# Index projection of a fused two-block transformer kernel: narrow weights held still while h moves, beside the first wide weight block

**Trace summary.** The page is one execution under the profiler, slowest core; times in us unless marked ns, Lnnn a source line. Parts: engine busy times, 40 slices in busy tenths (PEclk is TensorE's granted clock), DMA queues, the critical chain, the costliest instruction groups (busy, mean ns, idle before and its releaser), DMA issues.

```text
span 1761.2 us, 32562 instructions
## 1 busy us (share of the span) xinstructions
PE 1688.2 (96%) x11332; PEld 1504.0 (85%) x11332; DVE 1214.4 (69%) x2230; ACT 915.9 (52%) x1747; POOL 564.2 (32%) x228
## 2 busy tenths in 40 slices
PE   6998999999999999999999999998999999889998
PEld 3976899999999998788888878966789998679997
DVE  5357509689618993877777767769588877656666
ACT  3454544455469994454455554267544445554443
POOL 0870478989875555000000005402300005030000
PEclk8998999999999999999999999998899999999999
DMA  8763455555553335888877664354477764036663
GB/s 330 272 218 121 167 167 183 184 182 179 182 173 112 113 114 180 315 296 289 291 290 286 204 197 121 116 207 132 145 264 285 280 212 134 19 120 188 185 188 108
DMA packets 98427, 341.16 MB, mean 194 GB/s; under 512 B 12147, under 2 KB 16003, under 8 KB 98340
## 3 DMA queue, kind: packets, MB, share of 16 engines
q1 hardware_dynamic: 93988, 336.01, 56.4%
q10 hardware_dynamic: 4352, 4.02, 0.8%
HBM read 337.87 MB, written 1.07 MB: 192 GB/s over the span
## 4 chain that ended last, share of the span: by engine, by line
PE 87%; DVE 4%; ACT 3%; DMA 3%; issue 1%; SPq 0%; ACTq 0%; DVEq 0%
PE banks L620 25%; PE banks L621 25%; PE banks L622 25%; PE banks L917 3%; DMA arena<-in_ada 2%; DMA ada_ring<-in_ada 1%; PE banks L787 1%; PE banks L761 1%; PE banks L800 1%; DVE arena L1594 1%; ACT arena L1248 1%; DVE arena L1701 1%; PE banks L691 1%; PE banks L664 1%; ACT arena L1262 1%
## 5 line engine op out<-in xcount | busy, mean ns | idle before, releaser
L573 POOL TENSOR_TENSOR weights_low<-ring,weights_high 128x1024 fp32r<-128x1024 f32 x224 | 564.0, 2529 | 1015.6 <-DVE ht_low L1669 625.8
L1209 ACT ACTIVATE weights_high<-ring 128x1024 fp32r<-128x1024 f32 x480 | 505.5, 1054 | 486.3 <-PE banks L622 481.4
L620 PE MATMUL banks<-ht_high,weights_high 128*128 128x256 f32 x2008 | 582.4, 290 | 8.5 <-ACT ht_high L1226 4.4
L621 PE MATMUL banks<-ht_low,weights_high 128*128 128x256 f32 x2008 | 572.3, 285 | 0.0
L622 PE MATMUL banks<-ht_high,weights_low 128*128 128x256 f32 x2008 | 572.0, 285 | 0.0
L620 PEld LDWEIGHTS banks<-ht_high,weights_high 128*128 128x128 f32 x2008 | 389.1, 194 | 14.2 <-issue 11.4
L621 PEld LDWEIGHTS banks<-ht_low,weights_high 128*128 128x128 f32 x2008 | 389.4, 194 | 2.7
L622 PEld LDWEIGHTS banks<-ht_high,weights_low 128*128 128x128 f32 x2008 | 388.9, 194 | 0.0
L1649 DVE TENSOR_TENSOR weights_low<-ring,weights_high 128x1024 fp32r<-128x1024 f32 x256 | 315.0, 1231 | 40.1 <-ACT weights_high L1209 35.0
L620 PE MATMUL banks<-weights_high,ga_parts 128*128 128x512 f32 x504 | 197.8, 393 | 5.9 <-DVE ga_parts L1956 5.9
L621 PE MATMUL banks<-weights_low,ga_parts 128*128 128x512 f32 x504 | 197.3, 391 | 0.0
(11 more groups left out here) (262 smaller groups left out, 2309.5 us busy)
## 6 DMA issues: line engine op xcount, KB each, us to landing
ring<-in_stream SPq DMA_DIRECT2D x490, 512.0 KB, 3.6
arena<-in_ada SPq DMA_DIRECT2D x88, 512.0 KB, 3.9
ada_ring<-in_ada SPq DMA_DIRECT2D x56, 512.0 KB, 4.3
arena<-bias_rows ACTq DMA_DIRECT2D x1, 2048.0 KB, 8.0
X<-in_x SPq DMA_DIRECT2D x1, 1024.0 KB, 5.8
out<-X SPq DMA_DIRECT2D x4, 256.0 KB, 2.0
arena<-arena ACTq DMA_DIRECT2D x8, 127.5 KB, 5.4
arena<-in_norm_final SPq DMA_DIRECT2D x1, 512.0 KB, 4.4
```

The lines of the kernel that those rows point to most:

```text
L573: pool.tensor_tensor(WL[:, c % SLOTS, :], ring[:, c % SLOTS, :], WH[:, c % HIGHS, :], ALU.subtract)\
L620: pe.matmul(out, wh, xh, start=start, stop=False, **kw)
L621: pe.matmul(out, wh, xl, start=False, stop=False, **kw)
L1209: act.activation(WH[:, c % HIGHS, :], ring[:, c % SLOTS, :], ACT.Copy).then_inc(S["high_ready"], 1)
```

**Old kernel.**

| | us |
|---|---|
| median of 3 runs | 1767.11 |
| lowest, highest run | 1760.31, 1767.67 |
| the profiled execution's own time | 1762.95 |
| its span in the trace | 1761.2 |
| TensorE matmul busy in the span | 1688.2 (96%) |
| VectorE busy | 1214.4 (69%) |
| ScalarE busy | 915.9 (52%) |
| GpSimd busy | 564.2 (32%) |

**Reference program.**

```python
def first_block(x, c, w_ada, b_ada, norm_attn, norm_ffn, w_in, w_out, rel_bias,
              peer_wq, peer_subkeys, peer_u, peer_v, norm_final):
    mod = jnp.einsum('bd,lde->lbe', jax.nn.silu(c), w_ada) + b_ada[:, None, :]
    for l in range(DEPTH):
        sh1, sc1, g1, sh2, sc2, g2 = jnp.split(mod[l], 6, axis=-1)
        h = modulate(rms_norm(x, norm_attn[l]), sh1, sc1)
        x = x + g1[:, None, :] * hybrid_mixer(h, w_in[l], w_out[l], rel_bias)
        h = modulate(rms_norm(x, norm_ffn[l]), sh2, sc2)
        x = x + g2[:, None, :] * peer_ffn(h, peer_wq[l], peer_subkeys[l], peer_u[l], peer_v[l])
    return rms_norm(x, norm_final)
...
# widths of the input projection w_in: six of 512, then 4*64 index queries, 64 index keys, 4 index weights
PROJ_SIZES = (MOBA_WIDTH, MOBA_WIDTH, MOBA_WIDTH, DSA_WIDTH, DSA_WIDTH, DSA_WIDTH,
              IDX_HEADS * IDX_DIM, IDX_DIM, IDX_HEADS)
```

**Modification.** The narrow products are turned round: the 68 index weight columns stand still, in three passes h moves with 256 columns, and these products are made block by block beside the blocks of the first wide chunk. Their result (68 x 256) is copied to SBUF by ScalarE and turned by two transposes after the second wide chunk; the index keys' norm follows that. The order of the adaLN pieces changes (the last row piece comes three places ahead of the end), and the row is turned ahead of the sums. VectorE makes the lower part of chunk 0 before the modulation and that of chunk 1 behind the split of h, and GpSimd starts only when both are done. ScalarE makes two high parts ahead of the shift of h, and the masks' constants (384 columns) are loaded there instead of at the start.

```diff
--- before.py
+++ after.py
@@ -168,6 +168,11 @@
 
 ADA_START = [A_P, A_P + D, A_PT, A_PT + D, A_Y, A_Y + D]
 STARTS = len(ADA_START)
+
+
+START_ORDER = [("row", 0), ("acc", 0), ("row", 1), ("acc", 1), ("row", 2), ("acc", 2), ("row", 3), ("acc", 3), ("row", 4), ("acc", 4),
+               ("row", 5), ("acc", 5), ("row", 6), ("row", 7), ("acc", 6), ("acc", 7)]
+START_AT = {piece: c for c, piece in enumerate(START_ORDER)}
 ADA_MIXER1, ADA_OUT1 = [A_Y, A_Y + D], [A_XN, A_XN + D]
 
 A_QP = 2048
@@ -392,6 +397,7 @@
         window_rows = [slice(0, 60), slice(HD, HD + 60)]
         SQUARES = A(A_PT, D)
         WIKH, WIKL = narrow[:, 0], narrow[:, 1]
+        NARROW_T = A(A_SCORE, T)
         WGH, WGL = narrow[:, 0, :, 0:48], narrow[:, 1, :, 0:48]
         RELU = A(A_RELU, 2, T)
         WG = A(A_WG, DB, 48)
@@ -458,9 +464,11 @@
 
 
             for c in range(2 * DB):
+                kind, k = START_ORDER[c]
                 if c >= STARTS:
-                    sp.wait_ge(S["ada_used"] if c % 2 else S["row_pieces"], (c - STARTS) // 2 + 1)
-                sp.dma_start(A(ADA_START[c % STARTS], D), a["ada"][c % 2 * DB + c // 2]).then_inc(S[f"ada1_slot{c % STARTS}"], 16)
+                    before, nth = START_ORDER[c - STARTS]
+                    sp.wait_ge(S["row_pieces" if before == "row" else "ada_used"], nth + 1)
+                sp.dma_start(A(ADA_START[c % STARTS], D), a["ada"][k if kind == "row" else DB + k]).then_inc(S[f"ada1_slot{c % STARTS}"], 16)
             for c in range(SLOTS):
                 sp.dma_start(ring[:, c, :], a["stream"][c]).then_inc(S[f"slot{c}"], 16)
 
@@ -584,6 +592,7 @@
 
             def split_done(n):
                 pool.wait_ge(S["ht_by_dve"], 12 * (n + 1))
+            pool.wait_ge(S["low_by_dve"], 2)
             lows(2, chunk["wq"])
             split_done(1)
             lows(chunk["wq"] + 2, chunk["subkeys"])
@@ -823,7 +832,7 @@
                 pe.wait_ge(S["tab_loaded"], 32)
                 pe.matmul(banks[0:16, 4, 0:ROW_COLS], A(A_TAB, 16)[0:32, :], A(A_E, 2 * ROW_COLS)[0:32, 0:ROW_COLS],
                           start=True, stop=True).then_inc(S["rows_ready"], 1)
-                pe.wait_ge(S["const_loaded"], 32)
+                pe.wait_ge(S["const_loaded"], 16)
 
             pe.wait_ge(S["narrow_split"], 1)
             pe.wait_ge(S["csilu_ready"], 1)
@@ -831,26 +840,34 @@
                 if k == 3:
                     bias_by_distance()
                     norm_transpose(0)
-                c = 2 * k
+                c = START_AT["row", k]
                 pe.wait_ge(S[f"ada1_slot{c % STARTS}"], 16 * (c // STARTS + 1))
                 for hf in range(2):
                     m = pe.matmul(banks[0:1, 6 + hf, :], csilu[:, 0, k:k + 1], A(ADA_START[c % STARTS], D)[:, cols[hf]],
                                   start=k == 0, stop=k == DB - 1)
                 m.then_inc(S["row_pieces"], 1)
+            pe.wait_ge(S["row_taken"], 1)
+            for b in range(DB):
+                pe.transpose(banks[:, 5, 2 * b:2 * b + 1], A(ADA_ROWS[0], D)[0:1, b * P:(b + 1) * P], ident[0:1, 0:1])
             pe.wait_ge(S["ada_used"], ADA_BEFORE["qk1"])
             for b in range(DB):
-                pe.matmul(banks[:, 5, 2 * b + 1:2 * b + 2], ACC1[:, 1, b * P:(b + 1) * P], ones[:, 0:1], start=True, stop=True)
-            pe.wait_ge(S["row_taken"], 1)
-            for b in range(DB):
-                m = pe.transpose(banks[:, 5, 2 * b:2 * b + 1], A(ADA_ROWS[0], D)[0:1, b * P:(b + 1) * P], ident[0:1, 0:1])
+                m = pe.matmul(banks[:, 5, 2 * b + 1:2 * b + 2], ACC1[:, 1, b * P:(b + 1) * P], ones[:, 0:1], start=True, stop=True)
             m.then_inc(S["ada_summed"], 1)
             pe.wait_ge(S["rows_taken"], 1)
+            w = arrived_split(chunk["qk1"])
+            out = out_bank(OUTS["qk1"])
             for k in range(DB):
                 h_ready(0, k)
-                for t in range(TT):
-                    m = passes(banks[:, 4 + t, 0:68], h_tile(k, t), (WIKH[:, k, :], WIKL[:, k, :]), k == 0, k == DB - 1)
+                passes(out, columns_of(w, k * P, P), h_rhs(k), k == 0, k == DB - 1)
+                m = passes(banks[0:68, 4, 0:T], (WIKH[:, k, :], WIKL[:, k, :]), h_rhs(k), k == 0, k == DB - 1)
+            m.then_inc(S["chunk_used"], 1)
+            chunk_blocks(chunk["qk1"] + 1, out_bank(OUTS["qk1"] + 1), h_rhs)
+            pe.wait_ge(S["narrow_taken"], 1)
+            for t in range(TT):
+                m = pe.transpose(banks[:, 5, t * P:t * P + 68], NARROW_T[0:68, tile[t]], ident[0:68, 0:68])
             m.then_inc(S["ik_ready"], 1)
-            product("qk1", 18, h_rhs, lambda k: h_ready(0, k))
+            for m in range(2, 18):
+                chunk_blocks(chunk["qk1"] + m, out_bank(OUTS["qk1"] + m), h_rhs)
             pe.wait_ge(S["ik_normed"], 2)
             for t in range(TT):
                 m = pe.transpose(banks[:, 4, T + t * P:T + (t + 1) * P], IK[:, t, :], ident)
@@ -1232,12 +1249,13 @@
                         take_high(b - 1)
                 take_high(5)
 
-            def take(name, n, dst, func=ACT.Copy, scale=lambda m: 1.0):
+            def take(name, n, dst, func=ACT.Copy, scale=lambda m: 1.0, between=lambda m: None):
 
                 for m in range(n):
                     used(chunk[name] + m)
                     o = OUTS[name] + m
                     act.activation(dst(m), banks[:, 6 + o % 2, 0:T], func, scale=scale(m)).then_inc(S["out_taken"], 1)
+                    between(m)
 
             def exps(s):
                 n, w = s["n"], width(s)
@@ -1289,7 +1307,6 @@
 
             act.dma_start(WIK, a["wik"]).then_inc(S["wik_loaded"], 16)
             act.dma_start(const[:], a["const"][:, 0:C_MIXER1]).then_inc(S["const_loaded"], 16)
-            act.dma_start(A(A_CONST, C_ROPE - C_MIXER1), a["const"][:, C_MIXER1:C_ROPE]).then_inc(S["const_loaded"], 16)
             for dst, src in [(ada_b[:], a["ada_b"]), (norms[:], a["norms"]), (valid[:], a["const"][:, C_VALID:C_VALID + 4])]:
                 act.dma_start(dst, src).then_inc(S["vecs_loaded"], 16)
             act.dma_start(A(A_E, 2 * ROW_COLS)[0:32, :], a["rows"]).then_inc(S["tab_loaded"], 16)
@@ -1305,26 +1322,34 @@
             act.wait_ge(S["row_pieces"], DB)
             act.activation(A(ADA_ROWS[0], D)[0:1, :], banks[0:1, 6:8, :].rearrange("p a b -> p (a b)"), ACT.Copy)\
                 .then_inc(S["row_taken"], 1)
-            high(0)
+            for c in range(2):
+                high(c)
+            act.dma_start(A(A_CONST, C_ROPE - C_MIXER1), a["const"][:, C_MIXER1:C_ROPE]).then_inc(S["masks_loaded"], 16)
             scaled(0)
-            for c in range(1, HIGHS):
+            for c in range(2, HIGHS):
                 high(c)
 
 
             act.wait_ge(S["rows_taken"], 1)
             act.dma_start(bias_rows.ap(), A(A_R, ROW_COLS)[0:16, :]).then_inc(S["rows_stored"], 16)
 
-            act.wait_ge(S["ik_ready"], 1)
-            for t in range(TT):
-                act.activation(REL[:, t, 0:64], banks[:, 4 + t, 0:64], ACT.Square,
-                               accum_out=small[:, 40 + t:41 + t]).then_inc(S["ik_sums"], 1)
-            act.wait_ge(S["ik_sums"], 2)
-            act.activation(small[:, 42:44], small[:, 40:42], ACT.Sqrt, scale=1.0 / 64, bias=epsc[:]).then_inc(S["ik_rms"], 1)
-            act.wait_ge(S["rows_stored"], 16)
-
-            shifted = bass.AP(tensor=bias_rows, offset=0, ap=[[1, P], [ROW_COLS, 16], [1, T]])
-            act.dma_start(BIAS, shifted).then_inc(S["bias_loaded"], 16)
-            take("qk1", 18, lambda m: QK[:, m, :], scale=lambda m: 0.125 if m < 4 or 8 <= m < 12 else 1.0)
+            act.wait_ge(S["chunk_used"], 1)
+            act.activation(NARROW_T[0:68, :], banks[0:68, 4, 0:T], ACT.Copy).then_inc(S["narrow_taken"], 1)
+
+            def index_keys(m):
+                if m != 1:
+                    return
+                act.wait_ge(S["ik_ready"], 1)
+                for t in range(TT):
+                    act.activation(REL[:, t, 0:64], banks[:, 5, t * P:t * P + 64], ACT.Square,
+                                   accum_out=small[:, 40 + t:41 + t]).then_inc(S["ik_sums"], 1)
+                act.wait_ge(S["ik_sums"], 2)
+                act.activation(small[:, 42:44], small[:, 40:42], ACT.Sqrt, scale=1.0 / 64, bias=epsc[:]).then_inc(S["ik_rms"], 1)
+                act.wait_ge(S["rows_stored"], 16)
+
+                shifted = bass.AP(tensor=bias_rows, offset=0, ap=[[1, P], [ROW_COLS, 16], [1, T]])
+                act.dma_start(BIAS, shifted).then_inc(S["bias_loaded"], 16)
+            take("qk1", 18, lambda m: QK[:, m, :], scale=lambda m: 0.125 if m < 4 or 8 <= m < 12 else 1.0, between=index_keys)
             act.wait_ge(S["ikt_ready"], 1)
             act.activation(IKT, banks[:, 4, T:2 * T], ACT.Copy).then_inc(S["ikt_taken"], 1)
             act.wait_ge(S["index_ready"], 1)
@@ -1743,20 +1768,20 @@
                     dve.wait_ge(S["rows_ready"], 1)
```

(14 more changed lines are left out.)

**Forecast.** TensorE was taken to bound the stage; its products were to end 8.2 us earlier, with 0.3 us taken back by two transposes and their waits: 1767.1 - 8 = 1759 us, range 1752 to 1765 us.

**Effect.** The edit hardly moved the run time (-0.37%).

| | before | after |
|---|---|---|
| median, us | 1768.08 (10 runs) | 1761.8 (10 runs) |
| lowest to highest, us | 1760.31 to 1773.44 | 1756.22 to 1764.79 |
| profiled execution's span, us | 1761.2 | 1760.2 |
| ratio after/before | | 0.9963, 95% interval 0.9947 to 0.9978 |

The change takes 6.3 us off the median (0.37%). The two profiled executions differ by only 1.0 us, so the spans alone would mislead; the stage must be looked at.

The account below looks back on a forecast made before the run.

Parts of the forecast that it names:

- an early clock: Products of the first wide chunk: full clock returns 3.2 us into the mix, 33 products at 0.11 us, 8.2 us earlier end.
- The first size that missed: the clock's return: Mixed narrow and wide products: clock back 3.2 us in, after 15 products, at 38.9 us, as in the wide block before.
- A product at full clock: TensorE's products at granted clock 1.00: put at 0.11 us each, from 5.40/48 in the wide block before.
- the end of the first chunk: End of the mixed narrow and wide products: 42.6 us, or 45.9 us had the clock stayed at 0.50.
- The step that failed: the head: Chain ahead of the products: turning the row first removes 0.95 us, 0.7 us kept, products start near 35.7 instead of 36.4 us.
- The supply: GpSimd's parts for the wide chunks: starts near 41.5 us, 2.57 us a chunk against TensorE's 2.7 us, just keeps pace.
- the slower rival: Wide chunks: TensorE waits on later index keys and GpSimd's parts, clock falls again over several chunks, 1777 us; slower had 0.07.

**Why the prediction was right on the time and wrong in two of its steps.**

The forecast was 1759 us, 8 us less, within 1752 to 1765 us and most likely within 0.5% of the time before. Measured were 1761.8 us against 1768.1 us, 6.3 us or 0.37% less (ratio 0.9963, 0.9947 to 0.9978).

**The main cause: the narrow products were turned, weights still and h moving.** That alone, in the kernel before, took 1759.3 us against 1768.9 us (ratio 0.9937, 0.9921 to 0.9954), and ended the stage of the first 18 chunks at 95.4 us instead of 101.1 us. The whole change ended it at 95.2 us. With the narrow products put back, the rest of the change ended it at 101.5 us, and the time was 1765.1 us against 1768.3 us.

**Two prices make up the gain.** From the first product to the last take of the 18 chunks it took 64.7 us before (36.39 to 101.11) and 58.15 us after (37.05 to 95.20), 6.6 us less. First, 24 products fewer, at 0.119 us each at full clock, are 2.9 us. Second, the time at half clock: the granted clock was 0.50 for 13.4 us of products before (until 49.8 us) and for 4.8 us after (until 41.8 us). Products that take 0.213 us there take 0.119 us at 1.00, so each us at half clock loses 1 - 0.119/0.213 = 0.44 us: 5.9 us lost before, 2.1 us after, 3.8 us gained. With 0.2 us off for the two transposes (the three wide products around them took 0.54 us and not 0.36 us), the sum is 6.5 us, against the 6.6 us measured. The later start takes 0.7 us, which leaves the 5.9 us at the end of the stage. The full-clock price of a product with h still is an estimate for 68 columns; for 48 columns, near 1130 us of the kernel before, it is 0.111 us.

**The forecast of an early clock held; of its two reasons one did not.** The prediction named two things that should bring the clock back early, that the narrow products move 256 columns and that they stand among wide ones, and did not tell them apart. With the 24 turned products all ahead of the wide ones the clock was back at 40.9 us, just as they had ended, and the time was the same (1762.5 us, ratio 0.9962). With the turned products alone it was back at 40.6 us, before any wide one. With h still and 68 columns moving, but mixed block by block with the wide ones, all 72 products ran at 0.50 for 15.4 us, the clock came back at 54.9 us, and the kernel was a little slower than before (1771.8 us, ratio 1.0018). In the five traces where it was back early, 4.0 to 5.7 us after the first product, TensorE had made only products with weights still and 256 columns of h moving; in the three with h still it came back 3.2 to 3.6 us after the last of these, behind wide products alone. The place beside wide products or ahead of them did not decide it. A product of 68 moving columns costs as much as one of 256 at that clock, 0.21 us, and the clock stayed low for as long as they ran. Which part of the form counts, the columns that move or the 128 columns of weights loaded for each product, no run separates. The Trainium skill, page "TensorE: Matmul & The Clock Gate", section "What's actually happening", has it that "the default state is throttled, and activity releases the throttle". The rows agree that the clock is given by what TensorE does; they also show a TensorE that the profile calls busy without a gap for 15.4 us at half clock. The same page, section "Back-to-back issue gap", says that the spacing in a stream of weight loads and matmuls is set by both; the rows agree that the moving columns alone don't set it: with 68 columns moving it was 0.21 us behind weight loads of 128 columns, as with 256.

**The same is seen from the other side at full clock.** Between 1121 and 1137 us every kernel of this case makes 48 more products with h still, of 48 moving columns, which the change leaves alone. TensorE in stretches, kernel before:

```profile
1121.00:1127.90 6.90, 6.90 (x46) 1.00 0.51 150
1127.90:1131.50 3.60, 3.60 (x34) 1.00 0.04 11
1131.50:1132.00 0.50, 0.50 (x6) 0.87 0.00 0
1132.00:1134.60 2.60, 2.60 (x14) 0.50 0.00 0
```

They begin at 1127.87 us, at full clock and without a gap behind products of 256 moving columns, and are 0.111 us apart. At 1131.9 us the clock falls while they run, and they follow each other every 0.213 us. In all eight traces it fell 3.3 to 6.1 us after the first of them, in six while they still ran and in two within 0.8 us of the start of the last one, and TensorE had been busy without a gap for 8 us ahead of them. So idle time is not needed for the clock to fall here, and these 48 products are the next place where turning them might pay; no run tried it.

**The first size that missed: the clock's return.** It was put at 3.2 us after the first product and came after 4.8 us in the changed kernel, 4.0 us with the turned products alone, 5.7 us with them ahead of the wide ones, and 4.1 and 4.4 us in two kernels with the old order of the pieces. The 3.2 us had been read where TensorE was already at work when the wide products began, not behind a gap. A product at full clock was put at 0.11 us and took 0.119 us. With the start, this put the end of the first chunk at 45.2 us instead of 42.6 us. So of the 7.9 us that the forecast had for this stage 5.9 us came: 1.4 us went by the start and 0.7 us by the clock (1.6 us longer at half clock, at 0.44 each). That the kernel's time still moved by 6.3 us, near the forecast 8 us, is in part luck, since kernels that end this stage alike differ by more than the missing 2 us: the turned products alone and the changed kernel with the old order of the pieces both end it at 95.4 us and took 1759.3 and 1763.7 us.

**The step that failed: the head.** The products were to start 0.7 us earlier, since the row's turn (0.95 us) left the chain between the sums and h. They started 0.7 us later, at 37.05 us. The turn did leave, and at an equal clock it is worth 0.6 us (4.4 us from sums to products against 5.0 us). But the clock fell near 31.6 us, in the sums, which then took 3.33 us and not 1.99 us, and they began 0.3 us later: 1.34 + 0.27 - 0.95 = 0.66 us, the whole delay. The new order gives VectorE its last two pieces together, and its two adds of 1.28 us ran back to back until 31.2 us; with the old order the last add ended between 30.3 and 31.9 us, by when the pieces landed, so what the order costs is not shown. With the same new head products started at 35.14, 35.93, 36.66 and 37.05 us in four kernels. With the head as before and the rest changed the kernel took 1759.5 us (ratio 0.9953, 0.9937 to 0.997), so the head brought nothing that can be measured. Why the clock fell there is open: in the eight traces it fell anywhere between 31.6 and 35.0 us, in the sums, in the row's turn or in the gap before h.

**The supply held.** GpSimd, held until VectorE's second lower part at 42.1 us, never made TensorE wait in the wide chunks, which followed each other every 2.88 us in both kernels. So the slower rival, TensorE waiting for parts or index keys with its clock falling again, did not come: the granted clock was 1.00 from 42 us to the end of the stage. The new order of the lower parts did its share: with the turned products alone TensorE waited about 0.8 us for VectorE's two lower parts, the second of which ran beside GpSimd.

**What the other parts of the change are worth is not settled.** The turned products alone have a ratio of 0.9937 and the whole change 0.9963, so the rest would cost 0.26%; with the narrow products put back, the rest has a ratio of 0.9984 and would bring 0.16%. The two point in opposite ways, and the end of the stage shows less than 0.7 us in either direction. What holds in every trace is the early lead: at the transfer that the kernel before issues at 1148.1 us the five kernels with turned products are 4.7 to 6.4 us ahead of it, and the two others with h still 0.1 and 2.1 us behind it. Farther on single executions part by some us through the clock (0.86 against 0.90 at 1165 to 1250 us took 3.8 of 5.2 us of lead, and that stretch took 100.2 to 106.4 us in the eight traces), which is what makes such small parts hard to time.

**What to carry to other kernels.**

When one operand of a product is narrow, let it stand still and move the wide one: 24 products of 256 columns do the work of 48 of 68 columns at the same time per product, and where the clock is low when they begin, it comes back sooner. Where a stretch of narrow moving products begins at half clock, price it so for as long as it lasts and some us beyond, and don't hope that wide neighbours lift it; where it begins at full clock, reckon with a fall, which came here 3.3 to 6.1 us after its first product. Judge a change of 0.4% by the end of its own stage and by ten runs, not by the spans of two executions.

**What the hardware showed that was not expected.**

Mixing made it worse: 48 products of 68 moving columns spread among 24 of 256 kept the granted clock at 0.50 for 15.4 us and the 3.6 us behind it, 19 us in all, where the same 48 ahead of the wide ones had it back after 13.6 us (36.66 to 50.3 us).

A small cast on VectorE takes 0.2 us or 2.4 us, by what GpSimd does beside it. In order of time, kernel after:

```profile
42.00 0.22 DVE L1786 CAST ident_b<-const 128x128 bf16<-128x128 f32 x1
...
42.41 9.56 POOL L581 TENSOR_TENSOR weights_low<-ring,weights_high 128x1024 fp32r<-128x1024 f32 x4 [41.96 <-DVE weights_low L1674]
...
42.55 2.38 DVE L1792 CAST cmp_b<-arena 128x32 bf16<-128x32 f32 x1
```

The cast of 128 columns ahead of GpSimd's first subtraction took 0.22 us, that of 32 columns behind its start 2.38 us, about as long as one of GpSimd's (9.56/4 = 2.39 us). The cast of 128 columns itself is slow where GpSimd is already at work (from 41.32 to 51.97 us), with the turned products alone in the kernel before:

```profile
44.91 2.42 DVE L1774 CAST ident_b<-const 128x128 bf16<-128x128 f32 x1
```

The Trainium skill, page "SBUF — State Buffer", section "Who interferes with whom", says that the two engines share a pair of ports as an exclusive lock, which VectorE wants in its modes of two ports, and that whoever has it keeps it for a whole instruction; the traces agree. It cost nothing in the changed kernel, as no one waited for that cast.
